# Index keys of a two-block layer: projection made 64 columns wide instead of 128

### Which function is being tuned?

```python
# L = 1040 tokens (16 meta tokens and 1024), D_MODEL = 1024, N_IDX_HEADS = 8, IDX_DIM = 64, all float32
h = rms_norm(stream, mix_norm_g[l])
proj = h @ w_in[l]
u_conv, q, k, v, q_idx, k_idx, w_idx, gates = jnp.split(proj, split_at, axis=-1)
q_idx = rope(q_idx.reshape(bsz, seq_len, N_IDX_HEADS, IDX_DIM), pos)
k_idx = rope(k_idx[:, :, None, :], pos)[:, :, 0, :]          # one index head of keys, 64 wide
...
dots = jnp.einsum("bqhd,bsd->bqhs", qib.astype(jnp.float32), k_idx_f) * (IDX_DIM ** -0.5)
score = jnp.einsum("bqh,bqhs->bqs", wb.astype(jnp.float32) * (N_IDX_HEADS ** -0.5),
                   jax.nn.relu(dots))
...
vals, idx = lax.top_k(score, top_k)
```

### What does the change do?

The two units KI0 and KI1 become one unit KI. Its matmuls use only the first 64 columns of the weight tile, and alternate between the first 520 tokens, written to PSUM partitions 0 to 63, and the last 520 tokens, written to partitions 64 to 127. ScalarE then makes four copies of 64 partitions each, so that `raw` holds the same as before: every token's key on both halves of the partitions. The small unit WI moves ahead of SKI0, the swap of the queries moves behind the whole KI unit, and the rotation of PSUM bank pairs is one unit shorter. The number of matmul instructions of the projection (32 of 260 tokens) stays.

```diff
-        order = (["QI", "KI0", "SQI", "KI1", "SKI0", "WI", "SKI1"]
+        order = (["QI", "KI", "SQI", "WI", "SKI0", "SKI1"]
@@ TensorE
                 def swap_index_keys(half):
-                    emptied(pe, f"KI{half}")
+                    emptied(pe, "KI")
                     swap(f"SKI{half}", swap64, raw[:, 0, H * half:H * (half + 1)])
 
-                project_all("KI0", kiw[:, :, 0:P], 0)
+                b = begin("KI")
+                for s in range(2):
+                    for k in range(KT):
+                        for half in range(2):
+                            first = H * half + H // 2 * s
+                            mm = nc.tensor.matmul(ps[64 * half:64 * half + 64, b + s, 0:H // 2], kiw[:, k, 0:64],
+                                                  hT[:, k, first:first + H // 2], start=(k == 0), stop=(k == KT - 1))
+                mm.then_inc(full("KI"), 1)
                 emptied(pe, "QI")
                 swap("SQI", swap64, raw[:, 1, :])
-                project_all("KI1", kiw[:, :, 0:P], 1)
-                swap_index_keys(0)
 
                 b = begin("WI")
...
                 mm.then_inc(full("WI"), 1)
+                swap_index_keys(0)
                 swap_index_keys(1)
@@ ScalarE
+                filled(act, "KI")
                 for half in range(2):
-                    filled(act, f"KI{half}")
-                    nc.scalar.copy(half_of(raw[:, 0, :], half), halves(f"KI{half}")).then_inc(free(f"KI{half}"), 1)
+                    made = bank("KI")[64 * half:64 * half + 64, :, 0:H // 2]
+                    for e in range(2):
+                        ins = nc.scalar.copy(half_of(raw[64 * e:64 * e + 64, 0, :], half), made)
+                ins.then_inc(free("KI"), 1)
@@ VectorE
+                    emptied(dve, name)
                     for half in range(2):
                         y = half_of(kk[:, head, :], half)
-                        emptied(dve, f"{name}{half}")
```

### What does the profiler show before the change?

The page is one execution under the profiler, slowest core; times in us unless marked ns, Lnnn a source line. Parts: engine busy times, 40 slices in busy tenths (PEclk is TensorE's granted clock), DMA queues, the critical chain, the costliest instruction groups (busy, mean ns, idle before and its releaser), DMA issues.

```text
span 1160.0 us, 17256 instructions; the slowest of 8 cores (1151.3 to 1160.0 us)
## 1 busy us (share of the span) xinstructions
PE 1058.8 (91%) x6947; PEld 922.9 (80%) x6947; DVE 658.6 (57%) x1218; ACT 400.6 (35%) x751; POOL 223.3 (19%) x346
## 2 busy tenths in 40 slices
PE   2799999999999889998789998999999599999997
PEld 1278999689997878776668877498889478999897
DVE  1744312364623689987665652599979942145521
ACT  3253222424524689897342240300000234010001
POOL 1000000000004499700060000038883000000000
PEclk9999999999999899999889999899999888999999
DMA  8745222223231000000270039043037400789930
GB/s 268 259 146 181 73 102 73 83 90 120 73 92 42 1 1 2 1 1 2 76 254 1 1 109 331 1 155 136 1 127 271 161 1 1 255 295 341 340 135 19
DMA packets 23789, 133.94 MB, mean 115 GB/s; under 512 B 4032, under 2 KB 4880, under 8 KB 18464
## 3 DMA queue, kind: packets, MB, share of 16 engines
q1 hardware_dynamic: 23200, 132.32, 33.4%
q10 hardware_dynamic: 288, 0.54, 0.2%
q0 software_dynamic: 224, 0.01, 0.1%
HBM read 131.80 MB, written 0.52 MB: 114 GB/s over the span
## 4 chain that ended last, share of the span: by engine, by line
PE 33%; DVE 10%; DMA 4%; POOL 1%; ACT 1%; issue 1%; POOLq 0%; DVEq 0%; ACTq 0%
PE ps L1723 8%; PE ps L1541 7%; PE ps L1753 4%; PE ps L1949 3%; DMA weight_ring<-in_up 3%; PE ps L1852 3%; DVE relu_dots L2208 2%; DVE conv_T L2279 2%; PE ps L1923 2%; DVE conv_sums L2279 2%; PE ps L1819 1%; PE ps L1736 1%; POOL w_out_low L117 1%; DMA w_out<-in_w_out 1%; PE ps L1884 1%
## 5 line engine op out<-in xcount | busy, mean ns | idle before, releaser
L549 DVE TENSOR_TENSOR w_in_low<-w_in_ring,w_in_high 128x1024 fp32r<-128x1024 f32 (+2 forms) x52 | 61.2, 1186 | 155.2 <-ACT w_in_high L438 154.8
L359 PE MATMUL ps<-w_in_high,h_split 128*128 128x256 f32 x672 | 144.7, 283 | 0.0
L359 PEld LDWEIGHTS ps<-w_in_high,h_split 128*128 128x128 f32 x672 | 113.1, 192 | 0.1
L1723 PE MATMUL ps<-own_h_T,weight_ring 128*128 128x130 f32 (+1 forms) x704 | 89.3, 290 | 4.2 <-DVE own_h_T L2127 4.2
L1723 PEld LDWEIGHTS ps<-own_h_T,weight_ring 128*128 128x128 f32 x704 | 88.3, 196 | 5.4 <-DVE own_h_T L2127 4.5
L364 PE MATMUL ps<-h_split,w_in_high 128*128 128x512 f32 (+2 forms) x288 | 82.1, 393 | 1.6 <-DVE h_split L542 1.6
L438 ACT CAST w_in_high<-w_in_ring 128x1024 fp32r<-128x1024 f32 (+2 forms) x52 | 52.8, 1019 | 85.0 <-DMA w_in_ring<-in_w_in 84.7
L1723 PE MATMUL ps<-h_T,weight_ring 128*128 128x130 f32 x640 | 74.0, 278 | 5.3 <-DMA weight_ring<-in_up 5.3
L1723 PEld LDWEIGHTS ps<-h_T,weight_ring 128*128 128x128 f32 x640 | 73.4, 194 | 5.8 <-issue 5.8
L364 PEld LDWEIGHTS ps<-h_split,w_in_high 128*128 128x128 f32 (+2 forms) x288 | 51.8, 180 | 16.0 <-issue 1.8
L359 PE MATMUL ps<-w_in_high,h_high_first 128*128 128x256 f32 x224 | 63.8, 285 | 0.0
(11 more groups left out here) (433 smaller groups left out, 2368.5 us busy)
## 6 DMA issues: line engine op xcount, KB each, us to landing
weight_ring<-in_win SPq DMA_DIRECT2D x12, 2048.0 KB, 9.2
w_in_ring<-in_w_in SPq DMA_DIRECT2D x44, 512.0 KB, 4.4
weight_ring<-in_up SPq DMA_DIRECT2D x11, 2048.0 KB, 13.5
down_side<-in_down SPq DMA_DIRECT2D x10, 704.0 KB, 15.2
w_mod_shift_scale<-in_w_mod SPq DMA_DIRECT2D x3, 2048.0 KB, 24.6
weight_ring<-in_down SPq DMA_DIRECT2D x3, 1408.0 KB, 9.5
w_mod_gate<-in_w_mod SPq DMA_DIRECT2D x4, 1024.0 KB, 8.3
w_out<-in_w_out SPq DMA_DIRECT2D x2, 2048.0 KB, 14.9
```

What stands on the lines that cost most here:

```text
L359: mm = nc.tensor.matmul(ps[:, b + i // 2, WIDE * (i % 2):WIDE * (i % 2 + 1)], h[:, k, P * i:P * (i + 1)], w, start=start, stop=stop)
L549: nc.vector.tensor_tensor(w_tile(w_parts_in[1], v, k0, k1), w_tile(w_ring, v, k0, k1), w_tile(w_parts_in[0], v, k0, k1).bitcast(F32), ALU. ...
L1723: mm = nc.tensor.matmul(ps[:, b + j // 2, width * (j % 2):width * (j % 2 + 1)], w[:, k, P * j:P * (j + 1)], x[:, k, first:first + width], ...
```

### How long did it take before?

| what | value |
|---|---|
| median time of 3 runs | 1166.5 us (1164.44 to 1183.92) |
| span of the profiled execution, slowest core | 1160.0 us |
| spans of the 8 cores | 1151.3 to 1160.0 us, granted clock 0.965 to 0.968 |
| TensorE (PE) matmul busy | 1058.8 us, 91% |
| VectorE (DVE) busy | 658.6 us, 57% |
| ScalarE (ACT) busy | 400.6 us, 35% |

### Did it help?

Change in run time: -0.42%.

| | before | after |
|---|---|---|
| median of 20 runs | 1167.47 us | 1162.95 us |
| lowest run | 1162.6 us | 1161.5 us |
| ratio of the times, 95% interval | | 0.9958 (0.9944 to 0.9972) |
| span of the profiled execution, slowest core | 1160.0 us | 1159.6 us |

The granted clock is TensorE's, as a share of its full speed. The ratio is 4.9 us of 1167.5, with an interval of 3.3 to 6.5 us: faster, by much less than 2%.

The account below looks back on a forecast made before the run. TensorE was taken to set the pace up to the dot products, with the rotary tables limiting the gain: 3.3 us earlier, 0.3 us charged for the clock, about -3 us from 1166 us, so 1163.0 us, range 1159.5 to 1167.5.

Parts of the forecast that it names:

- The matmuls of the two halves run side by side: Key projection on TensorE: neighbouring matmuls in different column halves overlap, 7.0 instead of 14.0 us, unit ending near 716.2 us.
- The steps behind the unit: TensorE after the key projection: query swap (0.88 us) ends near 717.1, WI (some 2.2) near 719.2, both key swaps by 721.
- ScalarE's four copies: After the key projection: 0.59 us each, ending near 718.6 us, hidden behind the small WI unit.
- The wait for the rotary tables: Before the dot products: VectorE cannot start on the queries before 720.16 us, so these start only some 3.3 us earlier.
- ten VectorE steps: From the landing of the rotary tables to the dot products: about 0.7 us each, without a wait, ending near 727.4 us.
- A lower clock for the dot products after the longer idle: TensorE idles longer before the dot products and already runs them first at a low clock: 0.3 us more charged.
- The sum: Whole kernel: about -3 us from an undisturbed 1166 us, giving 1163.0 us.
- the starting point: Whole kernel before the change: an undisturbed time of 1166 us, from which the gain was subtracted.
- a 64-column matmul is quicker by itself: Key projection, rival posed with the experiments: without alternating halves records still take 7.2 us, ratio near 0.996; no chance given.
- the new order and one unit fewer bring the gain: Key projection, rival posed with the experiments: records may take 14 us, yet the ratio stays below 0.998; no chance given.
- The forecast's own way to a slower kernel: Key projection: halves do not overlap, unit ends at 723.2 us, dot products up to 1 us later, 1167.5 us in all.

### Why was the prediction right, and which of its terms was mis-sized?

The main cause of the measured 0.42% (4.9 us, interval 3.3 to 6.5) is that matmuls of 64 columns which alternate between output partitions 0 to 63 and 64 to 127 run side by side: the key projection took 7.2 us instead of twice 7.0, and the dot products started 16.3 us after its start instead of 21.1, on the mean of the eight cores. With every other part of the change kept and only the order of the loops altered, so that all matmuls of one half came before those of the other, the projection took 13.4 us, the dot products started after 21.5 us, and the time was 0.9992 (0.9966 to 1.0019) of the kernel before; the changed kernel on the same chip had 0.9925 (0.9881 to 0.9970). The two intervals touch, so it is the stage that decides: from the projection to the search 42.7 us against 38.0.

- **The matmuls of the two halves run side by side: held.** The forecast was 7.0 us for the whole projection, and 7.23 or 7.24 were measured on all eight cores, with the records (core 3) in pairs 6 to 7 ns apart and, behind the first pair, 219 ns from pair to pair: for two groups of 64 columns in fp32, 14.0 us became 7.2, a factor of 1.9. Ahead of the run this was an expectation of mine, which no row of the kernel before shows. The traces give the form of a matmul (128*64) and not its place in the array, so "column halves" is read from the halves of the output partitions that the kernel names. The steps behind the unit were close to the forecast as well. From the projection's start, on core 0, the unit ended after 7.24 us (forecast 7.0), the query swap gave way to WI after 8.15 (7.9), WI to the key swaps after 10.41 (10.0), and both key swaps had ended after 12.43 (11.8). WI, forecast at some 2.2 us, took 2.26, as in the kernel before (724.78 to 727.04 us on core 1).
- **ScalarE's four copies, forecast to be hidden: held.** They took 2.38 us, 0.59 each, and ended at 716.27 us on core 0, while TensorE was in the small unit WI, moved ahead of the key swaps, until 717.02.
- **The wait for the rotary tables: right in kind, mis-sized.** The prediction read on one core, the slowest, that VectorE could not begin before the tables landed, 11.2 us after the projection began, and let this hold back the whole kernel, for a gain of 3.3 us. Its ten VectorE steps were right: 7.2 us from the landing to the dot products on the slowest core after. That the change would not move the transfer was right too: the landing lies 8.5 us behind the projection's start on the mean of the cores, before and after. But it lies 5.3 to 10.2 us behind it on the single cores after (5.7 to 11.2 before). On three of the eight cores the tables held nothing back; their dot products came at 15.30 us, 5.6 to 5.8 earlier than before. The other five gained 3.5 to 5.5 us, and the mean of all is 4.8. With the tables' transfer issued ahead of a weight chunk of 2 MB, all eight had 15.3 us. There the floor is another one: VectorE has the query swap some 8.35 us after the projection's start and needs 6.9 us for its nine steps behind it, so that even this kernel does not get back all 7 us of the projection.
- **A lower clock for the dot products after the longer idle, charged at 0.3 us: did not come on the mean.** The 0.3 us was an estimate of mine. TensorE's idle just before the dot products was 1.7 us on every core before and 2.9 to 4.9 us after. They took 16.4 us on the mean of the cores before, at a granted clock of 0.85, and 15.9 after, at 0.88. On single cores it went either way (core 2: 15.6 before, 16.2 after). One execution of each kernel was read, so the sign of the 0.5 us is not shown to be the change's.
- **The sum.** The prediction had 3 us less; the ratio says 4.9, and the smallest gain that its interval allows, 3.3, is just above the forecast. The two errors account for it: the start of the dot products gained 4.8 us on the mean instead of 3.3, and the clock gave 0.5 us back instead of taking 0.3, which makes 5.3 us by the traces. That the forecast of 1163.0 us met the measured 1162.95 so closely is partly luck, because the starting point, 1166 us, was 1.5 us below the later median of 1167.47.
- **The rivals.** That a 64-column matmul is quicker by itself is refuted by a kernel whose matmuls came in blocks of eight of one half: inside a block their records start 219 ns apart, as those of 128 columns do. That the new order and one unit fewer bring the gain is refuted by the run with one half after the other, in which both were kept. The forecast's own way to a slower kernel was no overlap at all, with the dot products up to 1 us later. The run with one half after the other comes near it: the dot products came 0.4 us later than before on the mean, with 0.8 us still saved at its one change of half, and no difference in time could be measured.

### What carries over to other kernels?

Where 128 columns of weights hold the same 64 twice only to fill both halves of the partitions, use 64 columns, give each half of the output its own part of the data, and alternate the halves from matmul to matmul; the cost is a copy to the other half, which was free here because ScalarE had time (2.38 us, hidden behind TensorE's next units). Before taking such a saving at face value, look on every core, not on the slowest alone, for what lands next after the stage that shrinks: here 7 us of TensorE became 5.6 us or a little more on cores whose tables had landed in time, and 3.5 to 5.5 on the others. What VectorE does one step after the other behind the shortened stage (about 7 us) sets the floor.

### What did the runs show of the hardware that was not expected?

- Matmuls of the waiting half seem not to have waited for the whole queue of the other. At a change of half, four pairs of records started 6 or 57 ns apart, where inside a half the starts are 219 ns apart, and one change saved 0.8 us: an estimated 14.2 us without a change (63 steps of 219 ns and a last record of 0.38 us), 13.42 measured with one, 11.78 with three, 7.24 with a change at every instruction. In the kernel with blocks of eight instructions (16 records) of one half, the pairs begin when only 13 records have started, so the other half's first record seems to have started ahead of three that stand before it in the program. The records do not name their half, so this is inferred: had they all started in program order, only the last record of one half and the first of the other could have paired, a saving of one interval of 0.2 us at a change; four pairs and 0.8 us were measured.
- On the chip with the low clock, paired matmuls ran at a lower clock than single ones. The projection there ran at a granted clock of 0.83 on core 5 and took 8.61 us with pairs, and 7.64 to 8.61 us on all eight cores, while the kernel with one half after the other ran at 1.00 on the same core in 13.42 us, at 1.00 on five more, and at 0.95 and 0.94 on the last two. On the other chips the pairs ran at a granted clock of 1.00 and took 7.23 to 7.24 us on every core. On the low-clock chip the pairs were read in two executions (the other, with the tables earlier, took 7.80 to 8.76 us) and the other order in one. What makes the chips or the two orders differ was not tried.
- Going back from 64-column to 128-column weights left a gap. The first weight load of the swap behind the projection started 0.39 us after the last of the projection had ended on core 0, at the same moment as its matmul; before, there was no such gap and the load ran 0.22 us ahead. First the kernel after, then the one before, core 0 (PEld is the loading of weights):

```profile
713.77 0.74 PEld L1761 LDWEIGHTS ps<-raw_heads,masks 128*128 128x128 f32 x4 [0.39 <-issue]
713.78 1.14 PE L1761 MATMUL ps<-raw_heads,masks 128*128 128x260 f32 x4
```

```profile
713.91 0.85 PEld L1761 LDWEIGHTS ps<-raw_heads,masks 128*128 128x128 f32 x4
714.13 1.04 PE L1761 MATMUL ps<-raw_heads,masks 128*128 128x260 f32 x4
```

The load no longer runs ahead of its matmul, and the trace names nothing that it waited for ("issue"). The swap's first matmul starts 7.17 us after the start of the projection, where 32 pairs at 219 ns are 7.0, so the step from 64 to 128 columns cost less than 0.2 us here.
